# Six modulation units moved out of the banded attention into the last three input groups, in turned form

## What was changed

The six units 8 to 13 leave `fill_order(1)`, with their rows. They are computed in the turned form inside groups 3 (units 8, 9, 10), 4 (11, 12) and 5 (13), between two matmuls of a sweep: `behind={(k, t): ...}` puts a unit behind the matmuls of contraction step k and token tile t. Each is written into a PSUM bank that the group doesn't use (`MOD_BANK`). VectorE takes the results at fixed places of its own list. The load order in `weight_units` follows. In attention 1 gates 13 and 14 and the branches from 9 on are dealt to other steps, and steps 17 and 19 hold no item.

```diff
-    units += gate(0, 2) + mods(1) + gate(0, 3) + mods(3) + [("in", (3, 0), True, li)] + mods(2) + [("in", (3, 1), True, li)] + win(4) + win(5)
+    units += gate(0, 2) + gate(0, 3)
+    (third, fourth, fifth) = (win(g) for g in (3, 4, 5))
+    units += third[0:1] + mods(2) + third[1:] + mods(1) + fourth[0:1] + mods(1) + fourth[1:] + mods(1) + fifth[0:1] + mods(1) + fifth[1:]
...
-DIRECT_MOD = 14
+MOD_BANK = {8: 7, 9: 5, 10: 7, 11: 3, 12: 4, 13: 7}
...
-        return [[gate(10)], [branch(0), gate(11)], [branch(1)], [branch(2), mod(0)], [row(0), branch(3)], [gate(12)],
-                [branch(4), mod(1)], [branch(5), row(1)], [branch(6), mod(2)], [branch(7), row(2)], [branch(8), gate(13)], [branch(9), mod(3)],
-                [row(3)], [branch(10)], [branch(11), mod(4)], [branch(12), row(4)], [], [branch(13), mod(5)], [row(5)],
-                [gate(14)], [gate(15)], [branch(14)], [branch(15)]]
+        return [[gate(10)], [branch(0), gate(11)], [branch(1)], [branch(2)], [branch(3)], [gate(12)], [branch(4)], [branch(5)], [branch(6)],
+                [branch(7)], [branch(8)], [gate(13)], [branch(9)], [branch(10)], [branch(11)], [branch(12)], [gate(14)], [], [branch(13)], [],
+                [gate(15)], [branch(14)], [branch(15)]]
...
+                in_product(3, behind={(1, 4): lambda: mod_between(8), (3, 4): lambda: mod_between(9), (7, 2): lambda: mod_between(10)})
                 pe.wait_ge(oev_done.sem, now(oev_done, T))
-                pe.wait_ge(b_read.sem, now(b_read, 16))
+                pe.wait_ge(mod_done.sem, now(mod_done, 7))
+                in_product(4, behind={(2, 4): lambda: mod_between(11), (7, 1): lambda: mod_between(12)})
+                pe.wait_ge(mod_done.sem, now(mod_done, 9))
+                in_product(5, behind={(2, 4): lambda: mod_between(13)})
                 pe.wait_ge(mod_done.sem, now(mod_done, 10))
...
                         for kind, q in filling(br, i):
-                            if kind == "mod" and q < DIRECT_MOD:
-                                take_row(q)
...
+                for i in (8, 9, 10):
+                    take_direct(i)
                 rope(z[0][:, 1:T, :].rearrange("p t (n c) -> p t n c", c=32), 16, 8, c("c8"), c("s8"),
...
+                for i in (11, 12):
+                    take_direct(i)
...
+                take_direct(13)
                 ve.wait_ge(prep_act.sem, now(prep_act, 3))
```

More of the change, by code:

```diff
@@ L253, in fill_order @@
     branch = lambda c: ("branch", 16 * n + c)
-    mod, row = (lambda k: ("mod", at + k)), (lambda k: ("mod_row", at + k))
+    mod = lambda k: ("mod", at + k)
     if br == 1:
-        return [[gate(10)], [branch(0), gate(11)], [branch(1)], [branch(2), mod(0)], [row(0), branch(3)], [gate(12)],
-                [branch(4), mod(1)], [branch(5), row(1)], [branch(6), mod(2)], [branch(7), row(2)], [branch(8), gate(13)], [branch(9), mod(3)],
-                [row(3)], [branch(10)], [branch(11), mod(4)], [branch(12), row(4)], [], [branch(13), mod(5)], [row(5)],
-                [gate(14)], [gate(15)], [branch(14)], [branch(15)]]
+        return [[gate(10)], [branch(0), gate(11)], [branch(1)], [branch(2)], [branch(3)], [gate(12)], [branch(4)], [branch(5)], [branch(6)],
+                [branch(7)], [branch(8)], [gate(13)], [branch(9)], [branch(10)], [branch(11)], [branch(12)], [gate(14)], [], [branch(13)], [],
+                [gate(15)], [branch(14)], [branch(15)]]
     items = [gate(0), gate(1)]
@@ L264, in fill_order @@
     for k, where in enumerate((5, 13, 21, 29) if br == 2 else (5, 13, 21, 29, 35, 41)):
-        items[where:where] = [mod(k), row(k) if at + k < DIRECT_MOD else None]
+        items[where:where] = [mod(k), None]
     if br == 2:
@@ L415, in build @@
         dlam = at("dlam", [P, 4, 32], offset=BASE + 86176)
-        mod_row = at("mod_row", [P, 2, 256], offset=OTR + 17824)
         gs = at("gs", [P, 4, HALF], offset=TMP)
@@ L475, in mod_col @@
         def mod_col(i):
-            return FILL_BANK[("mod", i)] * BANK
-        def mod_t_col(i):
-            return FILL_BANK[("mod_row", i)] * BANK
+            return MOD_BANK[i] * BANK if i in MOD_BANK else FILL_BANK[("mod", i)] * BANK
         def pair_col(p):
@@ L521, in build @@
         vec_t, vec_done = Signal("vectors_transposed"), Signal("vectors_ready")
-        mod_mm, (row_done, mod_t) = Signal("mod_product", 24), (Signal(n, DIRECT_MOD - 8) for n in ("mod_row_ready", "mod_transposed"))
+        mod_mm = Signal("mod_product", 24)
         ahead_done = Signal("modulation_ahead", 4)
@@ L673, in left_bank @@
             kind, q = item
-            if kind == "mod" and q >= DIRECT_MOD:
-                return mod_done, q - 3
-            return {"gate": (g_out, q + 1), "branch": (b_read, q + 1), "mod": (row_done, q - 7), "mod_row": (mod_done, q - 3)}[kind]
+            return {"gate": (g_out, q + 1), "branch": (b_read, q + 1), "mod": (mod_done, q - 3)}[kind]
         block = ctx.enter_context(nc.Block())
@@ L898, in product3 @@
                     return ins
[L900 to L909, removed]
                 def mod_rows(layer, i, c0):
@@ L941, in mod_ahead @@
                     mod_rows(li + 1, MOD_ORDER[n], ahead_col(n))
[L943 to L950, removed]
                 def turn_channels(k):
@@ L1099, in fill @@
                         pe.wait_ge(sig.sem, now(sig, count))
-                    mod_form = mod_direct if item[0] == "mod" and item[1] >= DIRECT_MOD else mod_unit
-                    {"gate": gate_chunk, "branch": branch_chunk, "mod": mod_form, "mod_row": mod_transpose}[item[0]](item[1], **part)
+                    {"gate": gate_chunk, "branch": branch_chunk, "mod": mod_direct}[item[0]](item[1], **part)
                 def attention(br, ahead=None):
@@ L1305, in _, with mod_between @@
                 pe.wait_ge(pt_done.sem, now(pt_done, 4 * T))
-                in_product(3)
+                def mod_between(i):
+                    for sig, count in {8: ((b_read, 16), (g_out, 16)), 10: ((mod_done, 5),), 11: ((z_done, 3 * T + 4),),
+                                       12: ((z_done, 3 * T + 5),), 13: ((z_done, 4 * T + 3), (mod_done, 7))}.get(i, ()):
+                        pe.wait_ge(sig.sem, now(sig, count))
+                    mod_direct(i)
+                in_product(3, behind={(1, 4): lambda: mod_between(8), (3, 4): lambda: mod_between(9), (7, 2): lambda: mod_between(10)})
                 pe.wait_ge(oev_done.sem, now(oev_done, T))
-                pe.wait_ge(b_read.sem, now(b_read, 16))
+                pe.wait_ge(mod_done.sem, now(mod_done, 7))
+                in_product(4, behind={(2, 4): lambda: mod_between(11), (7, 1): lambda: mod_between(12)})
+                pe.wait_ge(mod_done.sem, now(mod_done, 9))
+                in_product(5, behind={(2, 4): lambda: mod_between(13)})
                 pe.wait_ge(mod_done.sem, now(mod_done, 10))
-                in_product(4)
-                in_product(5)
                 def turn_crossed(b, t, src):
@@ L1649, in round_quarter @@
                         nxt[0] += 1
[L1651 to L1656, removed]
                 def row_rms(which, t, junk):
@@ L2136, in _ @@
                 now = counts(li)
[L2138 to L2143, removed]
                 def take_direct(i):
                     ve.wait_ge(mod_mm.sem, now(mod_mm, i + 1))
+                    ve.wait_ge(mod_done.sem, now(mod_done, i - 4))
                     V.transpose(mod_turned[:, 2:4, :].rearrange("p b r -> p (b r)"), ps[:, mod_col(i):mod_col(i) + 64]).then_inc(vstep.sem, 1)
@@ L2387, in attention @@
                                 take_branch(q)
-                            if kind == "mod" and q >= DIRECT_MOD:
+                            if kind == "mod":
                                 take_direct(q)
-                            if kind == "mod_row":
-                                take_mod(q)
                 if li:
```

## The computation

```python
def modulation(cond, w_mod, b_mod):
    m = jax.nn.silu(cond) @ w_mod + b_mod            # (1024) @ (1024, 6144)
    return jnp.split(m[..., None, :], 6, axis=-1)    # shift1, scale1, gate1, shift2, scale2, gate2
...
    shift1, scale1, gate1, shift2, scale2, gate2 = modulation(cond, p['w_mod'], p['b_mod'])
    h = rmsnorm(x, p['g_mix']) * (1 + scale1) + shift1
    (rq, rk, rv, rg, wq, wk, wv, dq, dk, dv, mcq, mckv, mkr) = jnp.split(h @ p['w_in'], cuts, axis=-1)
    ...                                               # retention, banded (window), differential, latent attention
    branches = jnp.einsum('blnc,ncd->blnd', branches, p['w_branch'])
    gates = jax.nn.sigmoid((h @ p['w_gate'] + p['b_gate']).reshape(b, l, N_BRANCH, D_MODEL))
    mixed = jnp.sum(gates * branches, axis=2) @ p['w_out']
    x = x + gate1 * mixed
```

## Baseline

| | |
|---|---|
| three runs, median | 2325.38 us (2324.89 to 2325.85) |
| profiled execution | 2324.48 us |
| its span, first to last instruction | 2322.4 us |
| TensorE matmul busy | 2288.2 us (99%) |
| VectorE, ScalarE, GpSimd busy | 1273.2, 927.0, 748.0 us |
| granted TensorE clock, mean | 0.998 |
| DMA | 95 GB/s mean |

### Its profile

How to read it: one execution, slowest core, us unless ns; L and a number is a source line. 1 busy time by engine, 2 the same in 40 slices (tenths; PEclk the granted TensorE clock), 3 DMA queues, 4 the chain that set the end, 5 groups by cost and what they waited for, 6 DMA issues and landing times.

```text
span 2322.4 us, 40593 instructions
## 1 busy us (share of the span) xinstructions
PE 2288.2 (99%) x17116; PEld 2062.3 (89%) x17116; DVE 1273.2 (55%) x2230; ACT 927.0 (40%) x1767; POOL 748.0 (32%) x498
## 2 busy tenths in 40 slices
PE   7999999999999999999999999999999999999998
PEld 5888898888989998998988879888889899899897
DVE  4436448644336763763663473685434467547556
ACT  3435346634335331331363352555442443223223
POOL 0331221111333544544422303121113435544442
PEclk9999999999999999999999999999999999999999
DMA  9413222223242324223242142222232332222211
GB/s 317 139 57 113 83 95 81 78 74 114 97 123 73 91 91 128 73 91 123 77 138 74 39 134 86 90 67 92 74 110 83 108 91 74 75 72 77 88 60 68
DMA packets 221906, 221.62 MB, mean 95 GB/s; under 512 B 10582, under 2 KB 191390, under 8 KB 221470
## 3 DMA queue, kind: packets, MB, share of 16 engines
q1 hardware_dynamic: 212999, 193.77, 26.1%
q10 hardware_dynamic: 8727, 25.27, 3.2%
HBM read 209.90 MB, written 9.11 MB: 94 GB/s over the span
## 4 chain that ended last, share of the span: by engine, by line
PE 92%; DVE 3%; ACT 3%; issue 1%; POOL 1%; DMA 0%; SPq 0%; POOLq 0%; DVEq 0%; ACTq 0%
PE ps L897 50%; PE ps L1026 12%; PE ps L1562 11%; PE ps L1484 4%; PE ps L1167 3%; PE ps L1184 2%; PE ps L917 1%; PE ps L1128 1%; PE ps L1143 1%; PE ps L991 1%; PE ps L1113 1%; PE ps L1149 1%; PE ps L1386 1%; PE ps L908 1%; POOL w_lo L856 1%
## 5 line engine op out<-in xcount | busy, mean ns | idle before, releaser
L856 POOL TENSOR_TENSOR w_lo<-raw,w_hi 128x512 fp32r<-128x512 f32 (+1 forms) x486 | 737.8, 1548 | 1552.3 <-ACT w_hi L1634 998.2
L897 PE MATMUL ps<-h_hi,w_hi 128*128 128x320 f32 (+2 forms) x2368 | 615.1, 312 | 0.0
L897 PE MATMUL ps<-h_hi,w_lo 128*128 128x320 f32 (+2 forms) x2368 | 607.1, 309 | 0.0
L897 PE MATMUL ps<-h_lo,w_hi 128*128 128x320 f32 (+2 forms) x2368 | 606.7, 309 | 0.0
L897 PEld LDWEIGHTS ps<-h_hi,w_hi 128*128 128x128 f32 x2368 | 413.3, 188 | 7.1 <-issue 4.6
L897 PEld LDWEIGHTS ps<-h_lo,w_hi 128*128 128x128 f32 x2368 | 413.3, 188 | 0.2
L897 PEld LDWEIGHTS ps<-h_hi,w_lo 128*128 128x128 f32 x2368 | 413.0, 188 | 0.0
L1634 ACT ACTIVATE w_hi<-raw 128x2048 fp32r<-128x2048 f32 (+2 forms) x110 | 203.8, 1852 | 265.7 <-PE ps L1562 94.5
L1562 PE MATMUL ps<-w_hi,a_hi 128*128 128x512 f32 x440 | 172.3, 392 | 0.6 <-POOL w_lo L856 0.6
L2647 DVE TENSOR_SCALAR conv<-u_pad,vcol 128x642 f32<-128x642 f32 x88 | 90.1, 1024 | 150.9 <-ACT u_pad L2071 149.3
L1562 PE MATMUL ps<-w_lo,a_hi 128*128 128x512 f32 x440 | 171.3, 389 | 0.0
(11 more groups left out here) (347 smaller groups left out, 3476.3 us busy)
## 6 DMA issues: line engine op xcount, KB each, us to landing
raw<-in_w_mod SPq DMA_DIRECT2D x44, 1024.0 KB, 5.2
raw<-in_w_up SPq DMA_DIRECT2D x88, 512.0 KB, 4.9
raw<-in_w_gate SPq DMA_DIRECT2D x32, 1024.0 KB, 5.4
raw<-in_w_in SPq DMA_DIRECT2D x16, 1024.0 KB, 5.1
raw<-in_w_down SPq DMA_DIRECT2D x16, 1024.0 KB, 5.0
w_br<-in_w_branch ACTq DMA_DIRECT2D x8, 1024.0 KB, 4.9
raw<-in_w_out SPq DMA_DIRECT2D x8, 1024.0 KB, 5.0
raw<-in_w_down SPq DMA_DIRECT2D x8, 768.0 KB, 4.4
```

What stands on the lines that cost most here:

```text
L856: ins = nc.gpsimd.tensor_tensor(w_lo[part_slot(li, s)][:, c0:c1], raw[HOME[u]][:, c0:c1], w_hi[part_slot(li, s)][:, c0:c1].bitcast(F32), A ...
L897: ins = mm(out, w_at(w_hl[wi]), at_(x_hl[xi]), start=first and q == 0, stop=final and q == 2)
```

## Timing with the edit

The edit cost 0.54% of the run time.

The changed kernel takes 2337.17 us (median of 4 runs, 2336.3 to 2337.77) against 2325.14 for the kernel before on the same chip (4 runs, 2323.69 to 2325.85): a ratio of 1.0054, with a 95% interval of 1.0042 to 1.0067. It is slower by 12.0 us; 2336.3 was forecast. The profiled execution took 2337.22 us, its span is 2335.4 (before 2322.4).

What follows compares the result with a forecast made beforehand. TensorE, busy 99% of the span, was taken to bound the kernel, its attention 1 filling hiding a wait. Per layer +6.18 - 0.7 = +5.5 us, +11.0 in two, plus 0.9 for the median: 2336.3 us, range 2331 to 2340.

Steps and rivals of the forecast that it cites:

- The filling stood in a wait: Attention 1: units and rows only fill the 4.37 us VectorE-ordered chain from branch to score pair; removed, about 1.4 us idles.
- the 0.1 that the forecast gives unit 8: Attention 1, step 3: taking out unit 8 gives only 0.1 us, since the next score pair waits for its exponents anyway.
- Attention 1 gives back 0.7 us a layer: Attention 1 shortens by only 0.7 us a layer of the 8.8 us of list taken out.
- the 2.15 forecast: Attention 1 up to the last score pair: the early terms for units 8 to 12 and rows give back 2.15 us.
- the tail: Attention 1 from last score pair to group 3: 16.94 us of work plus 3.0 of waits, 19.9, 1.4 longer than before.
- the forecast's 8.8: Attention 1: six row-form units with their rows take 8.8 us of TensorE's list a layer, by starts.
- A turned unit takes ... 1.03 us by starts, and six of them are 6.18 us a layer: Groups 3 to 5: all 6.18 us a layer lie on the path, as TensorE never waits; bounds 6.0 to 6.6.
- The sum: Whole kernel: +5.5 us a layer, +11.0 in two; 2335.4 us profiled, plus 0.9 for the median, 2336.3 us.
- Moved loads cost nothing: Groups 4 and 5: the reordered weight loads still land in time, with 7.5 and 5 us left, costed at nothing.
- The whole 8.8 us comes back: Rival, 5%: the filling was real work, attention 1 shrinks by 8.8 us a layer, and the kernel takes 2320.1 us.
- Little change: Rival, 9%: attention 1 gives back 3.9 to 6.2 us a layer, kernel within 0.2%, about 2328 us.
- The clock falls in the tail: Rival, 12%: the granted clock halves in attention 1's thinned tail in both layers, and the kernel takes 2339.7 us.

Runs made afterwards that it cites:

- run 3: Changed kernel with VectorE taking each attention 1 branch chunk behind the next head's bias, one step later: 2326.61 us, ratio 1.001 to the kernel before.
- run 4: Changed kernel with units 8 to 13 computing only 4 of their 32 matmuls each, weight transfers and waits kept: 2327.45 us.
- run 5: Changed kernel with units 8 and 9 side by side in group 3, and 11 and 12 in group 4: 2335.58 us in one run.
- run 6: Kernel before the change, with only VectorE's order turned (branch chunk behind the next head's bias): 2328.14 us, ratio 1.0014 to the kernel before.
- run 8: Changed kernel, turned units back in attention 1, old load order and tail deal, VectorE's branches and unit results behind bias, ScalarE's first rounding two steps later: 2316.96 us, ratio 0.9964.
- run 9: Changed kernel with VectorE's branches behind the next head's bias, tail dealt as before, units 8 with 9 and 11 with 12 side by side: 2321.78 us, ratio 0.9987.
- run 2: Changed kernel with the six turned units back in attention 1, load order, groups and tail deal as before the change: 2323.53 us, ratio 0.9998 to before.

## Looking back

### Why the prediction came close, and the step that missed

**The filling stood in a wait.** Right, and shown: the chain from branch to score pair is 4.37 us before and after, 3.12 with VectorE's order turned (run 3). The idle times at the score pairs of steps 8, 10, 14 and 16 are 1.24, 1.68, 1.37 and 1.38 us for "about 1.4"; a fifth pair, at step 4, waits 0.85 us, as the 0.1 that the forecast gives unit 8 implies.

**Attention 1 gives back 0.7 us a layer.** It gave 0.90, and term by term: up to the last score pair 52.57 us became 50.39, 2.18 given back for the 2.15 forecast (0.08, 0.40, 0.23, 0.51, 0.96 and 0.00 for 0.1, 0.4, 0.2, 0.5, 0.95 and 0); the tail was forecast at 19.9 and is 19.79 us (229.23 to 249.02). The profile books 2.4 us of the tail as waits for the forecast 3.0, because a matmul's shown duration runs on into a wait; by starts, as the forecast reckons, four transposes ahead of such a wait take 1.37 us (234.72 to 236.09) for 1.35. For the same reason busy time fell by less (8.2 us) than the forecast's 8.8, which are by starts.

**The step that missed: "A turned unit takes ... 1.03 us by starts, and six of them are 6.18 us a layer".** Six cost 7.44, outside the bounds of 6.0 to 6.6. The body is right, 1.03 us in the groups too. But it was read from the unit's first start to the next start, and TensorE changes its tile on both sides, 0.35 us a unit (runs 4 and 5), of which only the 0.13 at the unit's end lies in the 1.03; the rest falls on the matmuls ahead and behind. It did so in the trace before, too: the transpose ahead of unit 14 takes 0.20 us to the unit's start at 334.52, where one ahead of a chunk in its own tile takes 0.02 (342.00 to 342.02, and 0.08 more in that chunk's first matmul).

```profile
334.32 0.27 PE L1184 MATMUL ps<-const,probs 128*128 128x128 f32 x1
```

The Trainium skill (TensorEngine Tiling (Array Packing), Key Properties) says that a change of tiling mode drains the engine. The trace agrees: the weight loads, which between group matmuls run under the matmul before, start with their own matmul at 256.05 and 257.08.

**The sum.** A layer moved by 6.54 us, not 5.5, so two by 2.1 us more than forecast. The median lies only 0.9 above the forecast because I had also added the 0.9 us by which the median before stood above its profiled execution, and the median after stands below its own, by 0.05 (the time outside the span is 0.3 us less, too); that the total came closer than its terms is chance.

**Moved loads cost nothing.** Right: the groups have no idle time in any run.

**The rivals.** *The whole 8.8 us comes back:* out. *Little change:* this needed 3.9 us from attention 1; it took another order on VectorE to give that. *The clock falls in the tail:* not in the changed kernel (1.00 in the windows of both stages, in both layers), but such a fall can come. In run 3 it fell in layer 1, behind the tail's waits of 0.78 and 0.93 us:

```profile
1381.80:1385.20 3.40, 3.40 (x23) 3.03 (x20) 1.21 (x5) 1.13 (x4) 0.00 (x0) 0.50 0.00 0
```

That layer's attention 1 took 66.79 us for 65.21, so this fall cost 1.6. The same waits stood in layer 0 of that run, and in both layers of the changed kernel, without a fall.

### What to carry to other kernels

Before work is taken off a busy engine, follow the wait that ends behind it to the engine that releases it: if that chain is as long as the work, only idle time is left, and the cheap repair is the order on the other engine. The repair counts only where that chain, and not the filling, ends last (runs 3 and 6). Price work that is moved between different neighbours with the change of tile on both of its sides, and put several such pieces side by side. After each repair ask what stands in the queue next; here it was a rounding that waited for weights.

### What the runs showed of the hardware

An excursion from 128 x 512 or 128 x 336 products to tiles of 32 columns costs TensorE 0.35 us beyond its matmuls (28 ns each), however many they are, and shows as busy time. And the clock's falls are not certain at a place: the fall of the earlier trace rows, behind 20 matmuls of 2 columns, came there in nine of the eleven profiled executions, but not in those of runs 8 and 9. The window around them in run 8 reads

```profile
1290.00:1320.00 30.00, 30.00 (x169) 26.28 (x168) 15.29 (x33) 10.72 (x14) 11.88 (x8) 1.00 0.24 75
```

Small gains are hard to see through them: run 2's ten executions spread over 6.7 us.
